# A two-layer encoder trunk: a token chunk in halves, earlier rest tokens, and three moved steps

## The chip, the cores and the metric

The kernel runs on 8 cores of one Trainium2 chip, cores 0 to 3 on one die and 4 to 7 on the other. The metric is the device time of the slowest core in microseconds, one launch. Each core has five engines with a queue each: TensorE (PE; its weight loads are PEld), VectorE (DVE), ScalarE (ACT), GpSimd (POOL) and SyncE (SP), which issues the transfers. The cores don't exchange anything.

## What is computed

Two layers of an encoder over 1024 tokens of width 1024, in float32. The first mixes by windowed grouped-query attention, the second by dilated attention in three groups; both also attend to 256 memory tokens. The reference, cut to its loop:

```python
for i in range(DEPTH):                       # DEPTH = 2
    if kind == 0:
        q, k, v, mq, gate = split_proj(x @ w_in_a[j], SPLIT_A)
        o_mix = mixer_a(...)                 # 12 heads, 4 key heads, |t - s| <= 128, sinks, rotary
    elif kind == 1:
        q, k, v, mq, gate = split_proj(x @ w_in_b[j], SPLIT_B)
        o_mix = mixer_b(...)                 # 3 groups of 12 heads, strides 1, 4, 16, rotary
    o_mem = memory_attention(to_heads(mq, MEM_HEADS), mem, w_mkv[i])   # 4 heads
    y = concat([o_mix, o_mem]) * silu(gate)
    x = layer_norm(ALPHA * x + y @ w_out[i], ln_g[i], ln_b[i])
```

## The kernel before, in words

**Split operands.** Every product is made of three matmuls (lines 1171 to 1173) over operands split in two: a high part, which ScalarE writes by a cast, and a low part, which VectorE writes as the difference (`less`, line 2081). So each piece of weights, chunk of tokens, key, probability and head output passes ScalarE and then VectorE before TensorE may use it; the semaphores `w_hi`/`w_lo`, `xT_hi`/`xT_lo`, `keys_hi`/`keys_lo` and `y_hi`/`y_lo` count them. All engines run their programs in order. The programs are loops over the same steps T, one written for each engine, and what stands ahead in a step goes first.

**Tokens.** A core owns 128 output rows. Its first layer takes 688 local tokens (`LOCAL`), and the other 448 of its 1136 columns (the "rest", `REST`) are needed only for some later units. The model width is eight chunks of 128 (`KC`). At the start, SP loads the local part of chunk 0 in two halves of 344 columns (`HL`) and the other chunks whole, with weight pieces of 512 KB in between (`load_x`, `load_piece`, lines 964 and 998 on). `X_PARTS` counts these parts: 9. `x_chunk` and `x_columns` (lines 744 and 754) say what a part is. ScalarE and VectorE split them in that order (`x_high_of` line 1728, `x_low_of` line 2272, and by `tokens_at` in the steps), and TensorE runs the first eight units chunk by chunk: 24 matmuls of 344 columns for each chunk, 12 for each half (lines 1348 on).

**Rest and memory keys.** From step 8 on TensorE makes the memory keys, one weight piece in two steps, and from step 24 the memory values, which first wait for the four keys of the first layer (`memory_values`, line 1386, `keys_lo` at 1391). The first unit of kind "k" comes at step 32. The eight rest parts are split at steps `REST_AT + REST_EVERY * k`, that is 9, 12, ... 30, and loaded into two buffers (`REST_STAGES`), so the load of part k waits for the split of part k - 2 (`load_rest`, line 969). Within a step ScalarE and VectorE take the rest part ahead of the key that is due (`keys_high` and `keys_low`, at steps 17, 19, 21 and 23 for the first layer).

**Weights.** A ring of three split pieces (`RING`) is filled two pieces ahead (`AHEAD`); the raw pieces have three buffers too. `weight_high` (line 1742) and `weight_low` (line 2088) split a piece.

**Output projection of layer 1.** Its 16 pieces are multiplied tile by tile: six token tiles, the last of 48 tokens and the others of 128, in the order `TILE_ORDER` (tile 5, then 0 to 4). The first six head outputs are multiplied early, for two tiles, in the last steps of the attention (`early_output`, line 1401: head e takes piece e // 2 and stands at steps `A_PROJ` + 0, 1, 2, 3, 5, 7); the third piece, `out_piece(AHEAD)`, is split at `A_PROJ + 3`. The last three pieces (`held`: 13, 14 and 15) are kept back, and each tile takes all three in turn, so tiles end one after another and their norms begin (lines 1448 on). A tile of 128 takes six matmuls of 512 columns for one piece and one half of the output columns.

**Second layer.** ScalarE's steps (`second_layer_steps`, line 2056) hold events (casts of turned probabilities and the like), evictions of finished units (`unit_out`, line 1763) and weight splits, in this order within a step.

Of the kernel before, what the change touches and what calls it, by code (L numbers as in the profile page):

```python
# [38 lines left out]
NE = D_INNER // P  # L39
# [7 lines left out]
KC = D // P  # L47
# [6 lines left out]
LOCAL = SPARSE + NEAR  # L54
# [26 lines left out]
X_PARTS = KC + 1  # L81
X_LOADS = (None,) * 7 + (0, 1)
X_STEPS = (None,) * 3 + (0, 1, 2, 3, 4, 5)
REST_AT, REST_EVERY = 9, 3
# [293 lines left out]
def encoder(nc, x_cols, x_rows, mem_cols, weights, rope_cos, rope_sin, own_cos, own_sin, mask_near,  # L378
            mask_far, mask_own, sink, ln_g, ln_b, identity, out):
    ctx = ExitStack()  # L380
    with ctx:
# [362 lines left out]
        def x_chunk(p):  # L744

            return max(p - 1, 0) if p < X_PARTS else p - X_PARTS

# [6 lines left out]
        def x_columns(p):  # L754

            return (slice(0, HL), slice(HL, LOCAL))[p] if p < 2 else (
                slice(0, LOCAL) if p < X_PARTS else slice(LOCAL, COLS))

# [194 lines left out]
        def _(sp):  # L953
# [11 lines left out]
            def load_x(p):  # L965
                if x_chunk(p) >= X_STAGES:
                    sp.wait_ge(xT_lo, x_chunk(p) - X_STAGES + 2)
                nc.sync.dma_start(x_source(p), x_cols[:, x_chunk(p), x_columns(p)]).then_inc(x_in[p], 16)
# [31 lines left out]
            load_x(2)  # L1000
            load_piece(1)
            load_x(3)
            load_piece(2)
            load_x(4)
            load_x(5)
            load_piece(3)
            load_x(6)
# [160 lines left out]
        def _(pe):  # L1168
# [16 lines left out]
            def project(U, unit, layer, step):  # L1185

                part = step - unit.first
                if part == 0:
                    pe.wait_ge(w_lo, unit.piece + 1)
                    if layer == 0 and unit.kind == "k" and unit.index == 0:  # L1190
                        pe.wait_ge(xT_lo, X_PARTS + KC)
                    if layer == 1 and U < UA + 2:
                        pe.wait_ge(*x1_low_done(LESS_ON_PE[-1], 1))
                        pe.wait_ge(*x1_low_done(LATE if unit.half else 2, 1))

                        pe.wait_ge(added, TOKEN_TILES + PLACE[[t for t in range(TOKEN_TILES) if (
                            TOKEN_TILES + t) % 8 == U % 2][0]] + 1)
                    elif U >= FIRST_UNITS + 2:
                        pe.wait_ge(*freed(U - 2))
# [139 lines left out]
            def first_projections(k):  # L1339
# [10 lines left out]
                for U, unit in units:  # L1350
                    if k > 0:
                        pe.wait_ge(xT_lo, k + 2)
                    elif U < 2:
                        pe.wait_ge(xT_lo, unit.half + 1)
# [71 lines left out]
            def first_output():  # L1426
# [20 lines left out]

                for n, t in enumerate(TILE_ORDER):
                    for m in range(PIECES_OUT_A - held, PIECES_OUT_A):
                        if n == 0:  # L1450
                            pe.wait_ge(w_lo, out_piece(m) + 1)
                        for j in range(2):
                            e = 2 * (m - per_half) + j
                            mm = branch_part(1, t, e, out_weights(m, j), False, e == NE - 1)
                        if t == LATE and m < PIECES_OUT_A - 1:
                            mm.then_inc(piece_done, 1)
# [266 lines left out]
        def _(act):  # L1723
# [136 lines left out]
            def first_layer_steps():  # L1860
# [4 lines left out]
                x_high_of(2)  # L1865
                weight_high(1)
                for T in range(A_STEPS):
# [35 lines left out]
                    if T == A_PROJ + 3:  # L1903
                        weight_high(out_piece(AHEAD))
# [152 lines left out]
            def second_layer_steps():  # L2057
                for T in range(B_STEPS + 1):
                    for key in events.get(("B", T - 1), ()):
                        event_high(key)  # L2060
                    due = at_step(T, "evict", 1)
                    if due is not None:
                        unit_out(*due, 1)
# [15 lines left out]
        def _(dve):  # L2079
# [132 lines left out]
            def first_layer_steps():  # L2212
# [5 lines left out]
                x_low_of(2)  # L2218
                weight_low(1)
                dve.wait_ge(zeroed, 2)  # L2220
                for T in range(A_STEPS):
# [47 lines left out]
                    if T == A_PROJ + 3:  # L2269
                        weight_low(out_piece(AHEAD))  # L2270
# [434 lines left out]
```

## Time and profile before

| | |
|---|---|
| median of 3 runs | 1010.71 us (1009.15 to 1024.72) |
| the profiled execution, its own time | 1010.3 us |
| its span, first to last instruction, on the slowest core | 1008.5 us |
| spans of the eight cores | 1003.7 to 1008.5 us |
| busy on the slowest core: PE, DVE, ACT | 994.5, 692.0, 462.5 us |
| DMA traffic of the core | 119.62 MB, mean 119 GB/s |

The span leaves 1.8 us of the profiled execution's time outside. The page and the rows are of one execution, taken on core 4, the slowest; rows of other cores say so. A row of the timeline has its start in the span, its length, engine and line, what it writes and reads, and in brackets the idle time of its engine ahead of it with what ended that. Matmuls overlap, so starts tell their pace and lengths do not.

### The profile page before, as it was taken

The page shows a single profiled execution, that of the slowest core. Times are in us where ns is not written, and L with a number is a line of the kernel's source. Part 1 is how long each engine was busy: PE and PEld are TensorE (multiplying, and loading weights), DVE is VectorE, ACT ScalarE, POOL GpSimd, SP SyncE. Part 2 cuts the span into 40 slices and gives each one's busy share as a digit, 9 for nine tenths or more (in the row PEclk, how much of TensorE's full clock was granted, in tenths as well). Part 3 has the DMA queues.
Part 4 walks back from the last instruction along what each step waited for, and adds up shares of the span by engine and source line. Part 5 has one row for each costly group of instructions (what it writes and reads, how often), then busy time and mean ns, then how long its engine had stood idle before and what let it go on. Part 6 is the DMA issues. An engine that isn't in the chain of part 4 may idle for free.

```text
span 1008.5 us, 16353 instructions; the slowest of 8 cores (1003.7 to 1008.5 us)
## 1 busy us (share of the span) xinstructions
PE 994.5 (99%) x6080; PEld 921.2 (91%) x6080; DVE 692.0 (69%) x1618; ACT 462.5 (46%) x956; POOL 21.2 (2%) x31
## 2 busy tenths in 40 slices
PE   8999999999999999999999999999999999999997
PEld 8988999999999999999987777899999999999985
DVE  4567557777676577657863334977777787777787
ACT  4554444543453354335543122375545455455554
POOL 0000000000000000000000001200000000000000
PEclk9999999999999999999999999999999999999999
DMA  9584122111111111122336542464444544334353
GB/s 253 160 235 136 56 78 71 45 54 57 57 57 57 57 45 69 44 76 85 112 121 199 178 150 88 154 216 140 144 132 143 167 148 148 145 126 126 125 167 126
DMA packets 37742, 119.62 MB, mean 119 GB/s; under 512 B 4528, under 2 KB 7088, under 8 KB 37664
## 3 DMA queue, kind: packets, MB, share of 16 engines
q1 hardware_dynamic: 37664, 118.58, 37.1%
q8 instruction: 49, 0.80, 0.3%
q14 instruction: 29, 0.24, 0.1%
HBM read 108.34 MB, written 10.04 MB: 117 GB/s over the span
## 4 chain that ended last, share of the span: by engine, by line
PE 89%; DVE 4%; DMA 2%; issue 2%; ACT 2%; POOL 1%; SPq 0%; DVEq 0%; ACTq 0%
PE proj L1171 18%; PE proj L1173 18%; PE proj L1172 18%; PE out L1172 4%; PE out L1173 4%; PE out L1171 4%; PE scores L1171 4%; PE scores L1173 4%; PE scores L1172 4%; PE turn L1252 3%; DMA work<-x_cols 2%; PE out L1659 1%; PE out L1278 1%; PE turn L1618 1%; DVE w_ops L2081 1%
## 5 line engine op out<-in xcount | busy, mean ns | idle before, releaser
L1171 PE MATMUL proj<-ops,w_ops 128*128 128x344 f32 (+2 forms) x928 | 311.6, 336 | 3.1 <-DVE ops L2081 2.8
L1173 PE MATMUL proj<-ops,w_ops 128*128 128x344 f32 (+2 forms) x928 | 305.9, 330 | 0.0
L1172 PE MATMUL proj<-ops,w_ops 128*128 128x344 f32 (+2 forms) x928 | 305.1, 329 | 0.0
L2081 DVE SCALAR_TENSOR_TENSOR w_ops<-raw,w_ops 128x1024 fp32r<-128x1024 f32 (+1 forms) x130 | 157.3, 1214 | 114.7 <-ACT w_ops L1756 109.2
L1756 ACT CAST w_ops<-raw 128x1024 fp32r<-128x1024 f32 (+1 forms) x129 | 134.6, 1047 | 126.1 <-PE turn L1418 43.7
L1171 PEld LDWEIGHTS proj<-ops,w_ops 128*128 128x128 f32 x928 | 174.7, 188 | 10.0 <-issue 4.4
L1173 PEld LDWEIGHTS proj<-ops,w_ops 128*128 128x128 f32 x928 | 174.5, 188 | 5.6
L1172 PEld LDWEIGHTS proj<-ops,w_ops 128*128 128x128 f32 x928 | 175.0, 189 | 5.0
L1828 ACT CAST ops<-turn 128x448 fp32r<-128x448 f32 (+3 forms) x96 | 35.5, 383 | 87.4 <-PE turn L1252 87.0
L1849 ACT ACTIVATE work<-work,soft 128x385 f32<-128x385 f32 (+2 forms) x96 | 56.9, 592 | 31.6 <-DVE soft L2116 29.2
L2108 DVE COPY work<-sinks_neg 128x1 f32<-128x1 f32 (+1 forms) x72 | 10.7, 149 | 71.8 <-PE scores L1173 71.7
L2081 DVE SCALAR_TENSOR_TENSOR ops<-turn,ops 128x448 fp32r<-128x448 f32 (+4 forms) x100 | 42.9, 440 | 8.9 <-ACT ops L1828 8.5
L1252 PE MATMUL turn<-ident,work 128*128 128x128 f32 (+2 forms) x276 | 45.8, 272 | 0.0
L2116 DVE CUSTOM_DVE_ANT_0 work<-scores,masks,sinks_neg 128x384 f32<-128x384 f32 (+1 forms) x72 | 43.7, 607 | 0.1
L1171 PE MATMUL scores<-kv,q_ops 128*128 128x256 f32 (+4 forms) x118 | 42.3, 358 | 0.3 <-DVE kv L2081 0.3
L2128 DVE TENSOR_SCALAR work<-work,soft 128x384 f32<-128x384 f32 (+2 forms) x96 | 38.9, 405 | 3.4
L2081 DVE SCALAR_TENSOR_TENSOR work<-work,trig 32x344 f32<-32x344 f32 (+1 forms) x80 | 39.7, 517 | 0.8
L1171 PE MATMUL out<-w_ops,ops 128*128 128x512 f32 x98 | 38.8, 396 | 0.0
L1173 PE MATMUL out<-w_ops,ops 128*128 128x512 f32 x98 | 38.6, 394 | 0.0
L1172 PE MATMUL out<-w_ops,ops 128*128 128x512 f32 x98 | 38.6, 394 | 0.0
L1172 PE MATMUL scores<-kv,q_ops 128*128 128x256 f32 (+4 forms) x118 | 36.4, 309 | 0.0
L1171 PE MATMUL proj<-w_ops,ops 128*128 128x512 f32 (+1 forms) x92 | 35.3, 384 | 0.4 <-ACT stage L1760 0.4
(307 smaller groups left out, 2018.9 us busy)
## 6 DMA issues: line engine op xcount, KB each, us to landing
raw<-weights SPq DMA_DIRECT2D x153, 512.0 KB, 4.0
work<-weights SPq DMA_DIRECT2D x14, 512.0 KB, 4.0
y_scratch<-work SPq DMA_DIRECT2D x16, 344.0 KB, 2.2
stage<-y_scratch SPq DMA_DIRECT2D x8, 344.0 KB, 3.6
work<-y_scratch SPq DMA_DIRECT2D x8, 344.0 KB, 3.6
work<-x_rows SPq DMA_DIRECT2D x1, 2560.0 KB, 11.9
x_scratch<-work SPq DMA_DIRECT2D x5, 512.0 KB, 3.2
work<-x_cols SPq DMA_DIRECT2D x7, 344.0 KB, 9.2
```

The lines of the kernel that those rows point to most:

```text
L1171: nc.tensor.matmul(dst, l[0], r[0], start=start, stop=False, **kw)
L1172: nc.tensor.matmul(dst, l[0], r[1], start=False, stop=False, **kw)
L1173: return nc.tensor.matmul(dst, l[1], r[0], start=False, stop=stop, **kw)
L1252: mm = nc.tensor.transpose(at_bank, a_s[n % 3][0:m, 1 + col:1 + col + P], ident[0:m, 0:m])
L1278: nc.tensor.matmul(OB[0][:, 0:2 * SPARSE].rearrange("p (a n) -> p a n", a=2), v[0], a_pT[0:keys, :, first:first + cols], start=c == 0, sto ...
L1756: nc.scalar.copy(w_half(n, 0, cols), raw_of(n)[:, cols]).then_inc(w_hi, 1)
L1828: cp = nc.scalar.copy(high, src)
L1849: nc.scalar.activation(s, s, ACT.Exp, bias=low[0:m, n % 4:n % 4 + 1], scale=-1.0, accum_out=zsum[0:m, n % 4:n % 4 + 1]).then_inc(exp_done, 1)
L2081: return nc.vector.scalar_tensor_tensor(out=dst, in0=a, scalar=1.0, in1=b, op0=ALU.mult, op1=op)
L2108: nc.vector.tensor_copy(s[0:m, 0:1], start)
L2116: nc.vector.tensor_tensor_reduce(s[0:m, 1:1 + keys], scores_b[0:m, col:col + keys], what, 1.0, start, ALU.add, ALU.min, low[0:m, n % 4:n % ...
L2128: nc.vector.tensor_scalar(p, p, z, None, ALU.mult).then_inc(p_done, 1)
```

## The change

1. Chunk 1 of the tokens is loaded and split in two halves too: `X_PARTS` becomes 10, the part numbers behind shift by one, and TensorE waits for each half.
2. `REST_EVERY` goes from 3 to 2, so the rest parts are split at steps 9, 11, ... 23, and each load of a rest part comes with them. The first half of the first "k" unit waits for the local tokens alone.
3. Pieces 13 and 14 of the first layer's output projection are multiplied over tiles 5 and 0 before piece 15; the other tiles are as before.
4. The split of the third output piece goes from step `A_PROJ + 3` to `A_PROJ + 5`, on ScalarE and VectorE.
5. In the second layer's projection steps ScalarE evicts a unit ahead of the events of the step.

```diff
--- before.py
+++ after.py
@@ -78,10 +78,10 @@
 X_STAGES, REST_STAGES = 6, 2
 REST = COLS - LOCAL
 
-X_PARTS = KC + 1
-X_LOADS = (None,) * 7 + (0, 1)
-X_STEPS = (None,) * 3 + (0, 1, 2, 3, 4, 5)
-REST_AT, REST_EVERY = 9, 3
+X_PARTS = KC + 2
+X_LOADS = (None,) * 8 + (0, 1)
+X_STEPS = (None,) * 4 + (0, 1, 2, 3, 4, 5)
+REST_AT, REST_EVERY = 9, 2
 CONSTANTS_AT, SPILL_AT = 24, 29
 
 
@@ -743,7 +743,9 @@
 
         def x_chunk(p):
 
-            return max(p - 1, 0) if p < X_PARTS else p - X_PARTS
+            if p >= X_PARTS:
+                return p - X_PARTS
+            return p // 2 if p < 4 else p - 2
 
         def x_arrived(p):
 
@@ -753,7 +755,7 @@
 
         def x_columns(p):
 
-            return (slice(0, HL), slice(HL, LOCAL))[p] if p < 2 else (
+            return (slice(0, HL), slice(HL, LOCAL))[p % 2] if p < 4 else (
                 slice(0, LOCAL) if p < X_PARTS else slice(LOCAL, COLS))
 
         def x_source(p):
@@ -964,7 +966,7 @@
 
             def load_x(p):
                 if x_chunk(p) >= X_STAGES:
-                    sp.wait_ge(xT_lo, x_chunk(p) - X_STAGES + 2)
+                    sp.wait_ge(xT_lo, 2 * (x_chunk(p) - X_STAGES + 1))
                 nc.sync.dma_start(x_source(p), x_cols[:, x_chunk(p), x_columns(p)]).then_inc(x_in[p], 16)
 
             def load_rest(k):
@@ -998,13 +1000,14 @@
             load_x(1)
             nc.sync.dma_start(raw[:, 0, HALF:D], weights[0, :, HALF:D]).then_inc(raw_in[0], 16)
             load_x(2)
+            load_x(3)
             load_piece(1)
-            load_x(3)
+            load_x(4)
             load_piece(2)
-            load_x(4)
             load_x(5)
+            load_x(6)
             load_piece(3)
-            load_x(6)
+            load_x(7)
             load_piece(4)
             for T in range(A_STEPS):
                 for n in splits.get(("A", T), ()):
@@ -1188,7 +1191,7 @@
                 if part == 0:
                     pe.wait_ge(w_lo, unit.piece + 1)
                     if layer == 0 and unit.kind == "k" and unit.index == 0:
-                        pe.wait_ge(xT_lo, X_PARTS + KC)
+                        pe.wait_ge(xT_lo, X_PARTS + (KC if unit.half else 0))
                     if layer == 1 and U < UA + 2:
                         pe.wait_ge(*x1_low_done(LESS_ON_PE[-1], 1))
                         pe.wait_ge(*x1_low_done(LATE if unit.half else 2, 1))
@@ -1348,10 +1351,10 @@
                 if k == KC - 1:
                     units.sort(key=lambda u: u[0])
                 for U, unit in units:
-                    if k > 0:
-                        pe.wait_ge(xT_lo, k + 2)
+                    if k > 1:
+                        pe.wait_ge(xT_lo, k + 3)
                     elif U < 2:
-                        pe.wait_ge(xT_lo, unit.half + 1)
+                        pe.wait_ge(xT_lo, 2 * k + unit.half + 1)
                     first = k % 2 * HALF + U // 2 * DH
                     mm = halves(BANKS[U][:, 0:HL], pair(w_of(n), slice(first, first + DH)),
                                 columns(unit, 0, k), k == 0, k == KC - 1)
@@ -1445,15 +1448,25 @@
                                 mm.then_inc(branch, 1)
                     mm.then_inc(branch if last else piece_done, 1)
 
+                def held_part(m, t):
+                    for j in range(2):
+                        e = 2 * (m - per_half) + j
+                        mm = branch_part(1, t, e, out_weights(m, j), False, e == NE - 1)
+                    return mm
+
+                for m in range(PIECES_OUT_A - held, PIECES_OUT_A - 1):
+                    pe.wait_ge(w_lo, out_piece(m) + 1)
+                    for t in TILE_ORDER[:2]:
+                        held_part(m, t)
+                pe.wait_ge(w_lo, out_piece(PIECES_OUT_A - 1) + 1)
                 for n, t in enumerate(TILE_ORDER):
-                    for m in range(PIECES_OUT_A - held, PIECES_OUT_A):
-                        if n == 0:
-                            pe.wait_ge(w_lo, out_piece(m) + 1)
-                        for j in range(2):
-                            e = 2 * (m - per_half) + j
-                            mm = branch_part(1, t, e, out_weights(m, j), False, e == NE - 1)
-                        if t == LATE and m < PIECES_OUT_A - 1:
-                            mm.then_inc(piece_done, 1)
+                    if n < 2:
+                        mm = held_part(PIECES_OUT_A - 1, t)
+                    else:
+                        for m in range(PIECES_OUT_A - held, PIECES_OUT_A):
+                            mm = held_part(m, t)
+                            if t == LATE and m < PIECES_OUT_A - 1:
+                                mm.then_inc(piece_done, 1)
                     if t == TOKEN_TILES - 1:
                         mm.then_inc(last_done, 1)
                     else:
@@ -1863,6 +1876,7 @@
                 x_high_of(1)
                 weight_high(0)
                 x_high_of(2)
+                x_high_of(3)
                 weight_high(1)
                 for T in range(A_STEPS):
                     if T == KEYS_AT:
@@ -1900,7 +1914,7 @@
                         sparse_rest(due[0])
                     for e in early_at(T, EARLY_SPLIT):
                         y_high(e)
-                    if T == A_PROJ + 3:
+                    if T == A_PROJ + 5:
                         weight_high(out_piece(AHEAD))
 
             def memory_high(i):
@@ -2056,10 +2070,12 @@
 
             def second_layer_steps():
                 for T in range(B_STEPS + 1):
+                    due = at_step(T, "evict", 1)
+                    if due is not None and T >= B_PROJ:
+                        unit_out(*due, 1)
                     for key in events.get(("B", T - 1), ()):
                         event_high(key)
-                    due = at_step(T, "evict", 1)
-                    if due is not None:
+                    if due is not None and T < B_PROJ:
                         unit_out(*due, 1)
                     group_out(T)
                     due = at_step(T, "split", 1)
@@ -2216,6 +2232,7 @@
                 x_low_of(1)
                 weight_low(0)
                 x_low_of(2)
+                x_low_of(3)
                 weight_low(1)
                 dve.wait_ge(zeroed, 2)
                 for T in range(A_STEPS):
@@ -2266,7 +2283,7 @@
                         rope(*due, 0)
                     for e in early_at(T, EARLY_SPLIT):
                         y_low(e)
-                    if T == A_PROJ + 3:
+                    if T == A_PROJ + 5:
                         weight_low(out_piece(AHEAD))
 
             def x_low_of(p):
```

The first place in the programs is ScalarE around the memory keys. `ops<-work` is the cast of a rest part, `kv<-proj` to `kv<-scores` those of the four keys of the first layer, `w_ops<-raw` a weight piece. Before:

```order
L1756 CAST w_ops<-raw 128x1024 [waits piece_done,raw_in0]
L1730 CAST ops<-work 128x448 [waits rest_in0]
L1916 CAST kv<-scores 128x256 [waits keys_done]
L1756 CAST w_ops<-raw 128x1024 [waits piece_done,raw_in1]
L1916 CAST kv<-scores 128x256 [waits piece_done]
L1730 CAST ops<-work 128x448 [waits rest_in1]
L1756 CAST w_ops<-raw 128x1024 [waits piece_done,raw_in2]
```

The rows of the changed program there, with the third and fourth key:

```order
L1769 CAST w_ops<-raw 128x1024 [waits piece_done,raw_in0]
L1743 CAST ops<-work 128x448 [waits rest_in0]
L1930 CAST kv<-scores 128x256 [waits keys_done]
L1769 CAST w_ops<-raw 128x1024 [waits piece_done,raw_in1]
L1743 CAST ops<-work 128x448 [waits rest_in1]
L1930 CAST kv<-scores 128x256 [waits piece_done]
L1769 CAST w_ops<-raw 128x1024 [waits piece_done,raw_in2]
```

Before, the fourth key's cast (the second `kv<-scores`) stands ahead of the sixth rest part, number 5; in the changed program all eight parts are ahead of it, and number 7 stands directly in front. VectorE's low parts stand in the same order.

The second place is ScalarE at the end of the first layer's attention: `ops<-turn` are turned probabilities, `ops<-stage` and `p_ops<-stage` a head output, `w_ops<-raw` the third output piece. Before:

```order
L1934 CAST ops<-stage 128x640 [waits y_in0]
L1935 CAST p_ops<-stage 128x48
L1756 CAST w_ops<-raw 128x1024 [waits unit_done,raw_in0]
L1828 CAST ops<-turn 128x3x128 [waits pv_done,t_ready]
L1828 CAST ops<-turn 128x2x64 [waits pv_done,t_ready]
L1828 CAST ops<-turn 64x64
L1934 CAST ops<-stage 128x640 [waits y_in1]
L1935 CAST p_ops<-stage 128x48
L1934 CAST ops<-work 128x640 [waits y_in2]
```

The same stretch of the changed program:

```order
L1948 CAST ops<-stage 128x640 [waits y_in0]
L1949 CAST p_ops<-stage 128x48
L1841 CAST ops<-turn 128x3x128 [waits pv_done,t_ready]
L1841 CAST ops<-turn 128x2x64 [waits pv_done,t_ready]
L1841 CAST ops<-turn 64x64
L1948 CAST ops<-stage 128x640 [waits y_in1]
L1949 CAST p_ops<-stage 128x48
L1769 CAST w_ops<-raw 128x1024 [waits unit_done,raw_in0]
L1948 CAST ops<-work 128x640 [waits y_in2]
```

The weight cast moved behind the turned probabilities and the next head output; VectorE's low part moved in the same way.

## Rows read from the trace of the kernel before

**Rows 1.** Page, part 1: busy us, share of the span, instructions of each engine.

```profile
PE 994.5 (99%) x6080; PEld 921.2 (91%) x6080; DVE 692.0 (69%) x1618; ACT 462.5 (46%) x956; POOL 21.2 (2%) x31
```

**Rows 2.** Cores: span and mean granted TensorE clock of cores 3 and 4.

```profile
core 3: 1007.0 us, clock 0.999
core 4: 1008.5 us, clock 0.997
```

**Rows 3.** Timeline, TensorE, core 4: start, us, instruction [idle before <-releaser].

```profile
12.06 0.62 PE L1171 MATMUL proj<-ops,w_ops 128*128 128x344 f32 x1 [1.96 <-DVE ops L2081]
75.18 0.47 PE L1171 MATMUL proj<-ops,w_ops 128*128 128x512 f32 x1 [0.68 <-DVE ops L2081]
515.07 0.30 PE L1171 MATMUL out<-ops,kv 128*128 128x128 f32 x1 [0.49 <-DVE ops L2081]
615.88 0.48 PE L1417 MATMUL scores<-w_ops,p_ops 128*96 128x512 f32 x1 [0.62 <-DVE w_ops L2081]
972.60 0.50 PE L1171 MATMUL proj<-w_ops,ops 128*128 128x512 f32 x1 [0.41 <-ACT stage L1760]
977.25 0.30 PE L1603 MATMUL turn<-ident,work 128*128 128x128 f32 x1 [0.32 <-DVE kv L2429]
```

**Rows 4.** Windows of TensorE, core 4: stretch, length, busy (x), granted clock.

```profile
12.20:15.30 3.10, 3.10 (x11) 0.50 1.01 302
```

**Rows 5.** Windows of TensorE, core 7, around its wait for the second chunk.

```profile
9.82:15.00 5.18, 3.53 (x22) 1.00 0.97 311
```

**Rows 6.** Timeline, core 4, second and third token chunk: ScalarE, VectorE, TensorE.

```profile
8.10 0.62 ACT L1756 CAST w_ops<-raw 128x512 fp32r<-128x512 f32 x1 [1.36 <-DMA raw<-weights]
10.24 0.76 ACT L1730 CAST ops<-work 128x688 fp32r<-128x688 f32 x1 [1.52 <-DMA work<-x_cols]
6.77 0.52 DVE L2081 SCALAR_TENSOR_TENSOR ops<-work,ops 128x344 fp32r<-128x344 f32 x1 [0.82 <-ACT ops L1730]
13.72 0.87 DVE L2081 SCALAR_TENSOR_TENSOR ops<-work,ops 128x688 fp32r<-128x688 f32 x1
17.48 0.32 PE L1171 MATMUL proj<-ops,w_ops 128*128 128x344 f32 x1
17.64 0.32 PE L1172 MATMUL proj<-ops,w_ops 128*128 128x344 f32 x1
```

**Rows 7.** DMA issues, 36 to 75 us, cores 5, 4, 3: median us to landing.

```profile
work<-x_cols SPq DMA_DIRECT2D x6, 224.0 KB, 4.1
work<-x_cols SPq DMA_DIRECT2D x6, 224.0 KB, 5.4
work<-x_cols SPq DMA_DIRECT2D x6, 224.0 KB, 6.0
```

**Rows 8.** Timeline, core 4: splits of rest tokens and keys, first memory value.

```profile
45.49 0.62 DVE L2081 SCALAR_TENSOR_TENSOR ops<-work,ops 128x448 fp32r<-128x448 f32 x1
62.57 0.41 DVE L2081 SCALAR_TENSOR_TENSOR kv<-scores,kv 128x256 fp32r<-128x256 f32 x1
61.30 0.37 ACT L1916 CAST kv<-scores 128x256 fp32r<-128x256 f32 x1
73.81 0.57 ACT L1730 CAST ops<-work 128x448 fp32r<-128x448 f32 x1 [3.46 <-DMA work<-x_cols]
63.13 0.47 PE L1171 MATMUL scores<-w_ops,ops 128*128 128x512 f32 x1
```

**Rows 9.** Timeline, core 4, around 515 us: ScalarE, VectorE, TensorE.

```profile
511.56 1.06 ACT L1756 CAST w_ops<-raw 128x1024 fp32r<-128x1024 f32 x1
515.64 0.73 ACT L1934 CAST ops<-work 128x640 fp32r<-128x640 f32 x1
513.24 1.22 DVE L2081 SCALAR_TENSOR_TENSOR w_ops<-raw,w_ops 128x1024 fp32r<-128x1024 f32 x1
515.84 0.39 PE L1171 MATMUL proj<-w_ops,ops 128*128 128x512 f32 x1
```

**Rows 10.** Timeline, core 4, ScalarE: the eviction at 972 us.

```profile
972.10 0.44 ACT L1760 COPY stage<-proj 128x344 f32<-128x344 f32 x1
```

## The prediction, made before the run

> **What bounds the kernel now.** I read the page's busy times first: TensorE is busy for 994.5 us of the 1008.5 us span [rows 1]. So only an idle stretch of TensorE, or a stretch at the lower clock, can be won or lost. The spans of the cores come next: core 4 is the last, core 3 is 1.5 us ahead of it [rows 2]. The time is that of the slowest core, so what core 4 gains counts only as far as core 3 follows. Then I read the timeline of TensorE on core 4 and took the rows that have idle time in front [rows 3]: 1.96 us at 12.06, waiting for the low half of the second token chunk; 0.68 us at 75.18, for the last columns of the rest of the tokens; 0.49 us at 515.07, for VectorE's low half of turned probabilities; 0.62 us at 615.88, for a weight piece of the output projection; 0.41 us at 972.60, for ScalarE's eviction, and 0.32 us at 977.25, for VectorE. Every edit of the change has one of these rows as its address. The granted clock is the last view: on core 4 it is 0.50, the lower of the two levels (1.2 GHz), right behind the 1.96 us wait [rows 4]; core 7 has a wait of 1.65 us in 5.18 us (3.53 us busy) and stays at 2.4 GHz [rows 5].
>
> I make the sum on core 4, against the profiled execution's own 1010.3 us (span 1008.5 and 1.8 around it), which is 0.4 below the median of the runs shown; so it stands for that median too.
>
> **Second chunk in halves.** ScalarE's cast at 8.10 is released by the transfer issued just ahead of the chunk and the one at 10.24 by the chunk itself [rows 6], so the first half lands between these two; I take the middle, 9.17. VectorE needs 0.52 for a half and 0.87 for a whole [rows 6]; ScalarE's 0.76 for a whole gives 0.45 for a half in proportion, an estimate. The low half is ready at 9.17 + 0.45 + 0.52 = 10.14, TensorE was free at 12.06 - 1.96 = 10.10, so some 0.2 us of the wait stay. The second half is ready at 10.24 + 0.45 + 0.52 = 11.2, ahead of its use at 10.3 + 12 x 0.16 = 12.2 (two matmuls of this stage start 0.16 apart [rows 6]). The chunk's 24 matmuls end at 10.3 + 3.8 = 14.1. Now the third chunk is late: its low half starts at 13.72 and takes 0.87 [rows 6], so TensorE goes on at 14.6 to 14.7, where before it began this chunk at 17.48 [rows 6]. That is -2.8 us on core 4, of which 12 matmuls at the lower clock are (3.10/11 - 0.16) x 12 = 1.5 [rows 4]. Bounds: if the first half lands at 8.10, the third chunk is late all the same, -2.9; if it lands only with the second at 10.24, TensorE starts at 11.3 after a 1.2 us wait, and reaches the third chunk at 16.6 if the clock falls as before, -0.9.
>
> The Trainium skill (DMA: Bandwidth & Descriptors, section on the anatomy of one DMA) puts a fixed cost of about 2.0 us on each DMA next to its bytes, measured on the GpSimd path, which speaks against halving: by it (an estimate) a half would land only some 0.4 us ahead of the whole, and the sum would be nearer the -0.9 end. The trace only has the halves of the first chunk, ahead of which nothing is queued; no run here shows them behind other transfers.
>
> **First keys on local tokens, rest every two steps.** The 0.68 us wait goes: the last rest columns are split 7 steps earlier and the first key unit waits for them only in its second half: -0.7. But the rest units now pass through the same two stage buffers in two steps each, where they had three. Rest 1, 3, 5 and 7 share one buffer, and each load waits for the split before it. A load takes 5.4 us from issue to landing on core 4, 4.1 on core 5, 6.0 on core 3 [rows 7]; the split takes 0.57 on ScalarE and 0.62 on VectorE [rows 8]. From the end of rest 1's split, 45.49 + 0.62 = 46.1, rest 7 lands at 46.1 + 3 x 5.4 + 2 x 1.19 = 64.7. What is queued behind it matters: in the new order ScalarE takes rest 7 ahead of the cast of the fourth key, in the same step, and both engines run in order. So the key's cast (0.37) ends at 64.7 + 0.57 + 0.37 = 65.6; VectorE does the rest's low half to 65.9 and then the key's, 0.41, to 66.3. Before, that low half ended at 62.57 + 0.41 = 62.98 and TensorE began the memory values, which wait for all four keys, at 63.13 without idle time [rows 8]. So a new wait of 66.3 - 63.0 = 3.3 us stands here (what the front gains moves both sides). Bounds: nothing with 4.1 us landings, where the chain ends at 62.4, and 5.1 with 6.0. The rests share the queue with weights more densely than before, so I stay with 3.3, the price of core 4's own row.
>
> **Held pieces over two tiles.** Piece 13 now has tile 0's six matmuls behind tile 5's, ahead of piece 14; they cover the 0.62 us: -0.6. Tile 5 is finished later by as much as tile 0's two pieces, but its norm comes behind tile 0's, which ends earlier, so I see nothing late. Bounds 0 and -0.6.
>
> **Weight split moved.** Before, VectorE's 1.22 us weight half at 513.24 stands ahead of the turned probabilities and makes the 0.49 us [rows 3, 9]; it goes. But the moved split is that of the third output piece, and the fifth early output head, which TensorE does at 515.84 [rows 9], waits for it. In the new order ScalarE's cast stands where the row at 515.64 is [rows 9], behind the y casts: 515.64 + 1.06 = 516.7, and VectorE's 1.22 behind it ends at 517.9. TensorE, 0.49 earlier, would be there at 515.35: a wait of 2.6. Net +2.1 on every core, since the same steps run on each. Bounds: 0 if both engines could do it right at 513.3 to 515.3, which the order excludes; -0.5 if TensorE did not need that piece; +2.6 if the 0.49 stays.
>
> **Eviction moved.** The 0.41 us goes; the next wait, 0.32 at 977.25, is on VectorE, whose work doesn't get shorter, so most comes back there: -0.1. Bounds -0.4, and +0.4 if the copy's 0.44 us [rows 10] pushes the three casts behind it.
>
> **Clock.** The new waits of 3.3 and 2.6 us are longer than the 1.96 us that was followed by 1.5 us lost on core 4. Core 7's shorter wait lost nothing. Bounds for two places: 0 and 3.0; I take one fall, +1.5, since the row nearest to these waits is core 4's.
>
> The Trainium skill (TensorE: Matmul & The Clock Gate, section What's actually happening) says that the throttled state is the default and that activity lifts it. Rows 4 agree, rows 5 do not show it; by the rule both new waits would cost, and the sum would be 1.5 higher.
>
> **Sum.** -2.8 + 3.3 - 0.7 - 0.6 + 2.1 - 0.1 + 1.5 = +2.7, so 1010.3 + 2.7 = 1013.0.
>
> **Rivals.** *A: the rests land in time.* The new wait at the memory values vanishes where a round, landing plus 1.19, stays under some 5.5 us, so landings of about 4.3 us or less. Core 5 has 4.1, cores 4 and 3 haven't [rows 7], but the front shifts transfers, and this median is from a stretch with other loads. Without that wait and without a clock fall the sum is -2.8 - 0.7 - 0.6 + 2.1 - 0.1 = -2.1: 1008.2, faster than before, so the other side of my forecast. 28%.
>
> *B: the clock falls twice, and core 3 leads.* Core 3 has the longest landings, so 5.1 us at the memory values, and less to win in front, as its mean clock of 0.999 leaves no room for a fall like core 4's [rows 2]. With 1007.0 + 1.8 = 1008.8, a front of some -1.0 (core 4's -2.8 without the clock's 1.5 and some waiting), -0.7, +5.1, +1.4 for the three later places and 1.5 or 3.0 for the clock, it ends at 1015.1 to 1016.6: 1016.0. For it: the waits are the longest in the kernel. Against: core 7's wait left the clock up. 20%.
>
> *C: the halves don't do what they say*, as both land with the whole: the front gives -0.9, and the sum is 1014.9. For it: the transfer queue is deep at that time. Against: VectorE was idle for 0.82 us ahead of the second half of the first chunk at 6.77 [rows 6], so those two came apart. 10%.
>
> *D: the moved split costs nothing*, as the fifth head isn't reached before the split is done. The sum loses 2.6 and the fall: 1013.0 - 2.6 - 1.5 = 1008.9. The working above speaks against it. 7%.
>
> **How the numbers follow.** The forecast, one new wait of each kind and one fall of the clock, has 35%; with A to D that is 100%. A alone reaches 1008, A with D 1008.2 - 2.6 = 1005.6, so the range begins at 1006; B ends it, at 1017. A measurement of this kernel can tell about 2%, 20 us, from no change; no case comes near it, as all edits together move less than 8 us, so "same" has nearly all of the chance and I leave 0.01 for each end.
>
> **What would show it.** Right: a wait of 2 to 4 us on the first memory value near 60 to 66 us, named for VectorE's key; a wait of about 2.6 us near 515 on VectorE's weight half; no waits at 615; a wait under 0.6 us at the second chunk, and one near 0.5 at the third. Wrong: no idle time at the first memory value, an uninterrupted 515, or a granted clock of 1.00 behind both waits on the slowest core.

## The result, and the profile after

On the first occasion the changed kernel took 1028.58 us (median of six executions, 1027.71 to 1028.83), the kernel before 1010.22: a ratio of 1.0182 (95% interval 1.016 to 1.0204), and outside the range of the prediction. On two later occasions, on two chips, the same kernel took 1015.33 and 1014.76 us, against 1008.92 and 1008.83 before: ratios of 1.0061 (1.0048 to 1.0074) and 1.0053 (1.0040 to 1.0067). The first number can only be understood with this: in each of those six executions two or four cores ran at a lower mean clock (in the profiled one at 0.81 for some 158 us), which the kernel before did in 12 of 77 executions on the later occasions and the changed one in 1 of 11 there, and the ratios of the later occasions leave such executions out. So the change costs 0.5 to 0.6% there, and the other 13 us of the first number came on the first occasion alone.

The page of the first execution shows where those 13 us lie; its slices are 25.7 us each, on core 7.

```profile
PE   9999999999999999999989999999999999999997
PEclk8888888999999999999989999999999999999999
```

TensorE is busy nearly everywhere, so no wait can hold 13 us. The second row shows it: the granted clock is below 9 tenths in the first seven slices. The list of cores says who else has that:

```profile
core 0: 1012.2 us, clock 0.996
core 4: 1008.6 us, clock 0.998
core 5: 1013.0 us, clock 0.994
core 6: 1024.8 us, clock 0.967
core 7: 1026.8 us, clock 0.966
```

Cores 6 and 7 are 12 us behind the rest, at 0.967 and 0.966. Core 4, at 0.998, is the fastest and has the span of before [rows 2]. The windows of core 7 (stretch, length, busy, granted clock) give the beginning and the end:

```profile
9.00:11.00 2.00, 2.00 (x15) 1.00 0.99 285
11.20:16.00 4.80, 4.37 (x25) 0.81 0.99 307
100.00:150.00 50.00, 50.00 (x276) 0.81 0.15 46
170.40:200.00 29.60, 29.60 (x199) 1.00 0.24 66
```

Until 11 us the clock is at its upper level (2.4 GHz), then at 0.81 to beyond 150 us, and at the upper level again from 170. In the 50 us from 100 on cores 0 to 5 start 314 to 320 matmuls and core 7 starts 276, so the pace falls to some 0.87, by less than the clock. The wait that the change took away stood at 10 to 12 us [rows 3]; that was reason enough to suspect the halves, and the first experiments are about that.

On core 4, which kept its clock, the rows that answer to those of before are these (idle time in brackets):

```profile
10.41 0.40 PE L1174 MATMUL proj<-ops,w_ops 128*128 128x344 f32 x1
14.38 0.40 PE L1174 MATMUL proj<-ops,w_ops 128*128 128x344 f32 x1
63.18 0.47 PE L1174 MATMUL scores<-w_ops,ops 128*128 128x512 f32 x1 [3.10 <-DVE kv L2097]
516.63 0.50 PE L1174 MATMUL proj<-w_ops,ops 128*128 128x512 f32 x1 [2.73 <-DVE w_ops L2097]
977.03 0.30 PE L1616 MATMUL turn<-ident,work 128*128 128x128 f32 x1 [0.69 <-DVE kv L2446]
986.63 0.33 PE L1631 MATMUL turn<-ident,work 128*128 128x128 f32 x1 [0.52 <-DVE work L2097]
```

The 1.96 us of [rows 3] is gone, the chunk begins at 10.41 in place of 12.06. The third chunk begins at 14.38 and not at 17.48 [rows 6]. The 0.68 at 75 and the 0.62 at 615 are gone as well. New are 3.10 us at 63 and 2.73 us at 516, and at 977 stands 0.69 where 0.41 and 0.32 stood, with 0.52 at 987 where before had 0.26. ScalarE and VectorE show what makes the two new ones. Around the memory values:

```profile
61.48 0.56 ACT L1743 CAST ops<-work 128x448 fp32r<-128x448 f32 x1 [1.23 <-DMA work<-x_cols]
61.95 0.36 ACT L1930 CAST kv<-scores 128x256 fp32r<-128x256 f32 x1
62.08 0.62 DVE L2097 SCALAR_TENSOR_TENSOR ops<-work,ops 128x448 fp32r<-128x448 f32 x1 [0.56 <-ACT ops L1743]
62.62 0.42 DVE L2097 SCALAR_TENSOR_TENSOR kv<-scores,kv 128x256 fp32r<-128x256 f32 x1
```

ScalarE waits 1.23 us for the last rest part to land, casts it, and only then casts the fourth key; VectorE's two low halves follow in the same order, and TensorE begins behind the second. Loads of a rest part took this on core 4 (median us to landing, again from 36 to 75 us), against 5.4 us before [rows 7]:

```profile
work<-x_cols SPq DMA_DIRECT2D x6, 224.0 KB, 5.0
```

At 516 us the moved split:

```profile
514.27 1.05 ACT L1769 CAST w_ops<-raw 128x1024 fp32r<-128x1024 f32 x1
515.35 1.22 DVE L2097 SCALAR_TENSOR_TENSOR w_ops<-raw,w_ops 128x1024 fp32r<-128x1024 f32 x1
```

The cast stands behind the y casts, VectorE's half runs from 515.35 to 516.57, and TensorE's early head begins at 516.63.

### The profile page after: what moved, and what is told of

Its sections match the earlier page's. It is cut to its first block, busy times and chain, and to the rows that moved or that the text cites. A ratio compares the mean times of both kernels' runs of the same rounds, so it can differ in the third digit from the quotient of the medians.

```text
span 1026.8 us, 16356 instructions; the slowest of 8 cores (1008.6 to 1026.8 us)
## 1 busy us (share of the span) xinstructions
PE 1012.6 (99%) x6080; PEld 939.8 (92%) x6080; DVE 693.3 (68%) x1619; ACT 463.6 (45%) x957; POOL 21.1 (2%) x31
## 4 chain that ended last, share of the span: by engine, by line
PE 90%; DVE 4%; DMA 2%; ACT 1%; issue 1%; POOL 1%; SPq 0%; DVEq 0%; ACTq 0%
PE proj L1174 18%; PE proj L1176 18%; PE proj L1175 18%; PE out L1176 4%; PE out L1175 4%; PE out L1174 4%; PE scores L1174 4%; PE scores L1176 4%; PE scores L1175 4%; PE turn L1255 3%; DMA work<-x_cols 2%; PE out L1672 1%; PE out L1281 1%; PE turn L1631 1%; PE turn L1603 1%
## 5 line engine op out<-in xcount | busy, mean ns | idle before, releaser
L1174 PE MATMUL proj<-ops,w_ops 128*128 128x344 f32 (+2 forms) x928 | 315.4, 340 | 1.1 <-DVE ops L2097 0.8
L1176 PE MATMUL proj<-ops,w_ops 128*128 128x344 f32 (+2 forms) x928 | 309.8, 334 | 0.0
L1175 PE MATMUL proj<-ops,w_ops 128*128 128x344 f32 (+2 forms) x928 | 309.0, 333 | 0.0
L1174 PEld LDWEIGHTS proj<-ops,w_ops 128*128 128x128 f32 x928 | 178.7, 193 | 7.6 <-issue 1.9
L1176 PEld LDWEIGHTS proj<-ops,w_ops 128*128 128x128 f32 x928 | 178.6, 192 | 5.7
L1175 PEld LDWEIGHTS proj<-ops,w_ops 128*128 128x128 f32 x928 | 179.0, 193 | 5.1
```

The source lines that it names most:

```text
L1174: nc.tensor.matmul(dst, l[0], r[0], start=start, stop=False, **kw)
L1175: nc.tensor.matmul(dst, l[0], r[1], start=False, stop=False, **kw)
L1176: return nc.tensor.matmul(dst, l[1], r[0], start=False, stop=stop, **kw)
```

## Experiments

Times are medians of all executions; ratios are to the kernel before on the same chip, with 95% intervals. The kernel before took 1009.15, 1008.92 and 1008.83 us on the three occasions of these twelve runs (1 to 4, 5 to 8, 9 to 12), each on another chip.

**1. The halves alone.** Part 1 of the change on the kernel before:

```diff
-X_PARTS = KC + 1
+X_PARTS = KC + 2
...
+            load_x(3)
             load_piece(1)
...
-                    if k > 0:
-                        pe.wait_ge(xT_lo, k + 2)
+                    if k > 1:
+                        pe.wait_ge(xT_lo, k + 3)
```

> Only the second token chunk in halves (part 1 of the change) on the kernel before. Theory H (the halves take away the wait near 10 us, and then some cores get a granted clock of 0.81 from about 11 to 169 us, some 16 us lost): 1021 to 1026 us in nearly every execution, two or more cores with a mean clock near 0.967, the others with spans of 1003 to 1007. Theory C (that stretch comes and goes with the chip's condition, whatever the kernel): about 1007 to 1009 us, and the stretch no oftener than in the kernel before on the same chip.

1008.27 us, ratio 0.9992 (0.9983 to 1.0001), and no core below a mean clock of 0.997 in any of 11 executions. H falls: halves alone bring no stretch at 0.81. They also gain only 0.9 us, not 2.8, a first piece of what the sum had wrong; the interval just reaches no change.

**2. All but the halves.** Parts 2 to 5 of the change, of which two are shown, on the kernel before:

```diff
-REST_AT, REST_EVERY = 9, 3
+REST_AT, REST_EVERY = 9, 2
...
-                    if T == A_PROJ + 3:
+                    if T == A_PROJ + 5:
```

> Parts 2 to 5 of the change without the halves. By the sum of the prediction without its first term: 1010.3 + 3.3 - 0.7 - 0.6 + 2.1 - 0.1 = 1014.3, and 1015.8 with one fall of the clock behind a new wait. Theory H: no stretch at 0.81 in most executions, so 1013 to 1017. Theory C: as often as in the changed kernel, so about 1028.

1015.69 us, ratio 1.0063 (1.0050 to 1.0076): 6.5 us above the kernel before on that chip, where the sum had 4.0 to 5.5. With the halves it is 6.4 and 5.9 on two other chips (runs 5 and 12), so beside the other parts their gain hardly shows. No core was below a mean clock of 0.992, and the 1028 of theory C didn't come. Without the halves the front wait still stands, on core 1:

```profile
12.23 0.40 PE L1171 MATMUL proj<-ops,w_ops 128*128 128x344 f32 x1 [2.07 <-DVE ops L2093]
```

and the lower level follows it, as on core 4 before:

```profile
12.20:18.20 6.00, 5.97 (x28) 0.72 0.98 312
```

**3. Halves, but TensorE waits for both** (against the changed kernel).

```diff
-                        pe.wait_ge(xT_lo, 2 * k + unit.half + 1)
+                        pe.wait_ge(xT_lo, 4 if k else unit.half + 1)
```

> The changed kernel, in which TensorE waits for both halves of the second chunk before it begins it; loads and splits stay in halves. A wait of about 1 to 1.4 us near 10 us comes back. If the wait that went is what brings the stretch at 0.81 (H): rare, 1013 to 1017 us. If it is the transfers or splits in halves, or the chip's condition (C): still in nearly every execution, 1027 to 1030.

1015.39 us, ratio 1.0057 (1.0043 to 1.0072). The wait was smaller than expected, 0 to 0.83 us; the longest, on core 0:

```profile
11.23 0.40 PE L1174 MATMUL proj<-ops,w_ops 128*128 128x344 f32 x1 [0.83 <-DVE ops L2097]
```

In run 2, on the same chip with the chunk whole, the eight cores waited 0.96 to 2.07 us. So both low halves together are ready not long after TensorE is free, and much of the wait goes without an early start on the first half. The time lies where H had it and not where C had it, but that doesn't raise H, which run 1 had taken down: C's number took the stretch of the first occasion for granted, and it didn't come on this chip in nearly every execution of any kernel.

**4. The parts that gain.** Halves, first key unit on local tokens, rest every three steps, held pieces, eviction; no moved split:

```diff
-REST_AT, REST_EVERY = 9, 2
+REST_AT, REST_EVERY = 9, 3
...
-                    if T == A_PROJ + 5:
+                    if T == A_PROJ + 3:
```

(against the changed kernel)

> Halves, the first key unit's wait for local tokens alone with the rest parts still every three steps, held pieces and eviction; the weight split stays where it was. By the prediction's terms 1010.3 - 2.8 - 0.7 - 0.6 - 0.1 = 1006.1 on cores that keep their clock, and no waits of over 1 us near 63 or 515 us. Theory H: the stretch at 0.81 all the same, so 1019 to 1023 us for the kernel. Theory C: 1005 to 1008.

1006.91 us, ratio 0.9979 (0.9970 to 0.9988): faster than both kernels, and the lowest median of this study. Its spans lie close together; the last and the first core are:

```profile
core 1: 1004.8 us, clock 0.998
core 4: 1003.1 us, clock 0.998
```

**5. The changed kernel again**, with no edit.

> The changed kernel itself once more. The first four runs showed the stretch at 0.81 in none of 11 executions with the halves alone, so H as first put has fallen. H2 (the halves and the other parts together bring the stretch, on any chip): 1026 to 1029 us, two or more cores with a mean clock near 0.967. C (the stretch was of the time and chip on which the first six executions were taken): 1013 to 1016 us, as the cores that kept their clock had spans of 1008.6 to 1014.6 there, with waits near 63 and 515 us on each core.

1015.33 us, ratio 1.0061 (1.0048 to 1.0074). One of six executions had cores at a lower mean clock (1075.32 us). On this chip C holds and H2, which says on any chip, falls.

**6. Rest parts every three steps** (against the changed kernel).

```diff
-REST_AT, REST_EVERY = 9, 2
+REST_AT, REST_EVERY = 9, 3
```

> The changed kernel with the rest parts every three steps again; the first key unit's first half still waits for local tokens alone. The prediction's second term says the wait near 63 us (2.1 to 4.0 us) goes and no wait comes near 75 us: 3.3 less, and up to 1.5 less by the clock behind it, so some 1009 to 1011 us. Rival: the loads are late anyway and the wait moves to the second half of the key unit near 78 us: 1013 to 1015.

1010.45 us, ratio 1.0017 (1.0009 to 1.0026), 4.9 us below the changed kernel. On core 1 the waits are

```profile
60.92 0.47 PE L1174 MATMUL scores<-w_ops,ops 128*128 128x512 f32 x1 [0.65 <-DVE kv L2097]
514.39 0.80 PE L1174 MATMUL proj<-w_ops,ops 128*128 128x512 f32 x1 [2.73 <-DVE w_ops L2097]
```

The wait at 63 has shrunk to 0.65 us, the longest of all cores. On most cores 0.2 to 0.6 us come back near 75 us, on core 5 1.71 us, ahead of the first scores and not of the key unit; the time is that of the first theory, and the rival falls.

**7. The weight split back at its old step** (against the changed kernel).

```diff
-                    if T == A_PROJ + 5:
+                    if T == A_PROJ + 3:
```

(on ScalarE and VectorE)

> The changed kernel with the weight split at its old step. The wait of 2.73 us near 515 us goes and the one of 0.49 us comes back: 2.2 less, and up to 1.5 less by the clock, so some 1010 to 1013 us. Rival (the split had nothing to do with it, the fifth early head waits for its y): no difference to the changed kernel.

1010.76 us, ratio 1.0026 (1.0003 to 1.0050), 4.6 us below the changed kernel. On core 2:

```profile
63.98 0.47 PE L1174 MATMUL scores<-w_ops,ops 128*128 128x512 f32 x1 [3.99 <-DVE kv L2097]
516.01 0.30 PE L1174 MATMUL out<-ops,kv 128*128 128x128 f32 x1 [0.49 <-DVE ops L2097]
```

The 2.73 us is gone and 0.49 is back, as the step said.

**8. Gains without halves** (on the kernel before, with the eviction and held pieces cut short here).

```diff
-                        pe.wait_ge(xT_lo, X_PARTS + KC)
+                        pe.wait_ge(xT_lo, X_PARTS + (KC if unit.half else 0))
...
+                def held_part(m, t):
...
+                    if due is not None and T >= B_PROJ:
+                        unit_out(*due, 1)
```

> The kernel with the wait for local tokens alone (rest every three steps), held pieces and eviction, without the halves: 0.7 + 0.6 + 0.1 below the kernel before, so 1.4 us below it. With the halves it was 1006.9; if the halves give what the halves alone gave (0.9 us), this is 1007.8.

1007.54 us, ratio 0.9989 (0.9980 to 0.9998): 1.4 below the kernel before, the sum of the three terms. But the gain isn't made where the first term had it. The wait of the key unit is gone, and on seven of the eight cores TensorE waits 0.3 to 2.0 us ahead of the first scores instead, the longest on core 5, where ScalarE waits 4.28 us for the last rest part with casts of `kv` queued behind it:

```profile
71.26 0.57 ACT L1740 CAST ops<-work 128x448 fp32r<-128x448 f32 x1 [4.28 <-DMA work<-x_cols]
75.92 0.36 PE L1171 MATMUL scores<-kv,q_ops 128*128 128x256 f32 x1 [1.99 <-DVE kv L2093]
```

The kernel before has 0.3 to 0.9 us there on four cores, the changed kernel, whose rest parts are all split by then, none.

**9. The key ahead of the rest part** (against the changed kernel).

```diff
+                    if keys_evicted_at(T) is not None:
+                        keys_high(*keys_evicted_at(T))
                     for p in tokens_at(T):
                         x_high_of(p)
...
-                    if keys_evicted_at(T) is not None:
-                        keys_high(*keys_evicted_at(T))
```

(and the same with the low halves on VectorE)

> The changed kernel, in which ScalarE and VectorE take the key that is due ahead of the rest part of the same step. If the wait near 63 us is made by the queue (the fourth key's cast stands behind rest part 7, which has not landed), the fourth key now stands behind part 6 and a weight piece only: the wait of 2.1 to 4.0 us becomes some 1.1 us (from one core's rows: part 6 cast at 57.4, weight cast to 59.1, key's low half to 60.9, TensorE free at 59.9), so 1012 to 1014 us. Rival (the key itself is late on TensorE, or the weights): no difference to the changed kernel, 1015.3.

1012.11 us, ratio 1.0029 (1.0018 to 1.0039). On core 2 the fourth key's cast at 59.89 now stands ahead of the last rest part, which still waits 1.50 us for its transfer, and TensorE waits 1.30 us, on other cores up to 1.43:

```profile
59.89 0.36 ACT L1930 CAST kv<-scores 128x256 fp32r<-128x256 f32 x1
61.75 0.57 ACT L1743 CAST ops<-work 128x448 fp32r<-128x448 f32 x1 [1.50 <-DMA work<-x_cols]
61.72 0.47 PE L1174 MATMUL scores<-w_ops,ops 128*128 128x512 f32 x1 [1.30 <-DVE kv L2097]
```

**10. Three buffers for the rest parts** (against the changed kernel, the work area made 80 columns wider to hold them).

```diff
-X_STAGES, REST_STAGES = 6, 2
+X_STAGES, REST_STAGES = 6, 3
```

> The changed kernel with three stage buffers for the rest parts in place of two, so that each load is issued six steps ahead of its split and not four. If the two buffers make the chain (landing plus split, four times in a row), the wait near 63 us goes, and the fall of the clock behind it: as with every three steps, 1010 to 1011.5 us. Rival (the transfers of that stretch are simply too dense, so landings get longer): a wait over 1 us stays, 1012 to 1015.

1010.83 us, ratio 1.0017 (1.0008 to 1.0026), the time of every three steps. What is left at the memory values is, on core 2 and nearly the same on all others,

```profile
60.83 0.47 PE L1174 MATMUL scores<-w_ops,ops 128*128 128x512 f32 x1 [0.57 <-DVE kv L2097]
```

about the length of the rest part's low half (0.62) that still stands ahead of the key on VectorE. Each load is issued earlier and takes longer, 5.3 to 6.4 us (medians of the cores, 36 to 75 us) against 4.4 to 5.3 in the changed kernel, and the long wait goes all the same. So the length of a landing by itself is not the cause; the chain through two buffers is.

**11. The gains without the moved eviction** (against the kernel of run 4).

```diff
-                    due = at_step(T, "evict", 1)
-                    if due is not None and T >= B_PROJ:
-                        unit_out(*due, 1)
                     for key in events.get(("B", T - 1), ()):
                         event_high(key)
-                    if due is not None and T < B_PROJ:
+                    due = at_step(T, "evict", 1)
+                    if due is not None:
                         unit_out(*due, 1)
```

> Halves, first key unit on local tokens with the rest every three steps, and held pieces; the eviction stays behind the events. The prediction had 0.1 us for the moved eviction; the rows of the changed kernel have 0.70 and 0.52 us of waits near 977 and 987 where the kernel before has 0.41, 0.32 and 0.26, so it may be worth nothing: 1006.6 to 1007.2, against 1006.9 with it.

1007.34 us, ratio 0.9982 (0.9972 to 0.9992). With the eviction it was 0.9979: no difference that the intervals can tell.

**12. The changed kernel a third time**, with no edit.

> The changed kernel a third time. C (no stretch at 0.81 belongs to the kernel): 1014.3 to 1016.4 us as on the second occasion. If the stretch belongs to the kernel on some chips: 1026 to 1029 in nearly every execution.

1014.76 us, ratio 1.0053 (1.0040 to 1.0067), 1013.78 to 1015.29, and no core below a mean clock of 0.992: again as C has it.

## Why the prediction was right or wrong

**The time and the range.** 1028.58 lies outside 1006 to 1017. The step that failed is the one on the clock: it knew only the lower of the two levels, for some 3 us behind a wait, and the rows of before had nothing else to read. A stretch of 158 us at 0.81 that costs 13 to 16 us was no term and no rival. Runs 1, 5 and 12 show that neither the halves nor the whole change bring it on the chips of the later occasions; why all six executions of the first occasion had it stays open. One of the six of the kernel before took 1024.72 us, so the kernel may have had a part in it on that chip; no run shows it or excludes it. The Trainium skill (TensorE: Matmul & The Clock Gate, section Seeing it yourself) has a peak-current limiter that takes a whole die to 13/16 of the clock, 81.2%, once three of its cores run dense matmuls, and holds it while the load lasts. The level agrees with the 0.81 of the rows. The rest doesn't: cores 4 and 5 of the same die kept 0.998 and 0.994, the stretch ended at 170 us under the same load, and most executions with eight busy cores have none. One execution of the kernel before, of 1134.53 us, is as the page has it, with mean clocks of 0.813 to 0.816 on the four cores of a die. For the rest the measurement decides, as by the rule as it stands every execution of either kernel would be slower. Against the same kernel without that stretch, 1015.33 and 1014.76 us, the range holds, but the sum of +2.7 us is too small: measured are +6.4 and +5.9. Two of its terms were mis-sized, the front and the short falls of the clock, as follows.

**Halves in front: -2.8 predicted, -0.9 measured** (run 1). The mechanism came as told: the first half starts without a long wait, and the third chunk is late instead, by 0.2 to 0.9 us on the cores that show it. On core 4 of the first execution the chunk's split is this:

```profile
9.05 0.48 ACT L1743 CAST ops<-work 128x344 fp32r<-128x344 f32 x1
9.75 0.51 DVE L2097 SCALAR_TENSOR_TENSOR ops<-work,ops 128x344 fp32r<-128x344 f32 x1
13.36 0.88 DVE L2097 SCALAR_TENSOR_TENSOR ops<-work,ops 128x688 fp32r<-128x688 f32 x1 [0.24 <-ACT ops L1743]
```

The low half of the third chunk begins at 13.36 and ends at 14.24, TensorE goes on at 14.38; the prediction had 14.6, and rival C falls as a mechanism. That its -0.9 is the measured number is luck. 1.5 of the 2.8 us was the clock that fell on core 4 in that one execution of before; without it core 4 would have ended level with core 3. On the other seven cores the wait was at most 1.65 us and no fall followed it. In the median execution of before on the chip of run 1 the last core has 1007.4 us at a mean clock of 0.998, so probably no such fall, and there was less to win. The size was taken from an execution that wasn't typical in just this place.

By the estimate from the Trainium skill (DMA: Bandwidth & Descriptors, section on the anatomy of one DMA) a half would land 0.4 us ahead of the whole. Where both casts were released by their transfers, on ten cores of the changed kernel's three profiles, they stand 0.7 to 1.5 us apart, and there the measurement decides against the estimate. Where the second cast follows the first without a wait the rows can't tell. The first chunk's halves, which the prediction has with nothing queued ahead, stand behind half a weight piece in the program. On core 7 of run 5:

```profile
8.13 0.48 ACT L1743 CAST ops<-work 128x344 fp32r<-128x344 f32 x1 [0.61 <-DMA work<-x_cols]
9.66 0.48 ACT L1743 CAST ops<-work 128x344 fp32r<-128x344 f32 x1 [1.05 <-DMA work<-x_cols]
```

**First keys and rest: +3.3 for the wait, measured 2.0 to 4.0** on all cores but those at 0.81. Right in mechanism, place and size: the last rest part was to land at 64.7, which is 61.6 with the 3.1 us that the front gained on core 4, and its cast began at 61.48. Run 9 shows that the key's place behind the last rest part is more than half of the wait, run 10 that the chain through two buffers makes that part late. Rival A falls, as the landings of 4.3 us or less that it needs came on no core: the medians were 4.4 to 5.3 us in the three profiles of the changed kernel.

**The wait for local tokens, held pieces, eviction: -0.7 - 0.6 - 0.1**, together -1.4 predicted and measured (run 8, interval 0.2 to 2.0). That the sum fits so well is in part luck, as with the rest every three steps the first wait moves on to the first scores; it takes the early rest parts to be rid of it. The 0.62 us of the held pieces is gone. The eviction's share is nothing that run 11 can tell: VectorE is the next to be waited for, as said.

**Weight split: a wait of 2.6 predicted, 2.73 measured** on every core, net 2.24 in waits. Rival D falls.

**Clock: +1.5 predicted, about twice that measured.** Taking away one of the two waits gave 4.9 and 4.6 us by medians, 4.4 and 3.5 by ratios (runs 6 and 7), where the waits alone are some 3 and 2.2. The granted clock behind them accounts for the rest, as the rows of one execution show. On core 0 of run 5, the last core of that execution, the two waits

```profile
62.75 0.47 PE L1174 MATMUL scores<-w_ops,ops 128*128 128x512 f32 x1 [2.96 <-DVE kv L2097]
517.75 0.80 PE L1174 MATMUL proj<-w_ops,ops 128*128 128x512 f32 x1 [2.73 <-DVE w_ops L2097]
```

were both followed by the lower level, in the 6 us behind each:

```profile
62.80:68.80 6.00, 6.00 (x20) 0.72 0.68 202
517.80:523.80 6.00, 6.00 (x18) 0.50 0.17 55
```

0.28 and 0.50 of 6 us are lost there, 1.7 and 3.0 us. Core 7 of the same execution, with a wait no shorter at the second place and 2.63 us at the first, lost nothing and ended 4.5 us earlier:

```profile
62.40 0.47 PE L1174 MATMUL scores<-w_ops,ops 128*128 128x512 f32 x1 [2.63 <-DVE kv L2097]
```

```profile
62.40:68.40 6.00, 6.00 (x26) 1.00 0.82 236
515.80:521.80 6.00, 5.99 (x30) 1.00 0.42 121
```

Of the 16 cores of runs 5 and 12, nine had the fall behind the first wait and eleven behind the second. In both runs the last core had both. The prediction took one fall, as one core would; rival B, with two falls at 1.5 each, gave 1016, +5.7, and was nearest. Its falls came, its premise didn't: core 3 was to wait 5.1 us at the memory values and to end last, and on the first occasion it waited 2.48 us and core 7 was last. The Trainium skill (TensorE: Matmul & The Clock Gate, section What's actually happening) says that the throttled state is the default and activity lifts it, and that the watching of activity runs free and isn't reset when a kernel starts. The trace agrees with the first wherever the lower level follows a wait. The second would fit that the same wait of 2.73 us was followed by it on eleven cores and not on five; no run here shows it by itself. For the last core the page's rule, read as both new waits costing, was the better one.

With front at -0.9 and the clock at some +3 the sum is -0.9 + 3.3 - 0.7 - 0.6 + 2.2 + 3.0 = +6.3, against +6.4 and +5.9. The +3 is partly read from the same times, so this shows that the terms are enough and not that each is exact.

## What to carry to other kernels

When a step is moved to free one wait, look up who needs its product next: the split moved by two steps removed 0.49 us and cost 2.73, as the semaphore that the fifth early head waits for tells ahead of any run. Before a chain of loads through few buffers is sped up, add landing and split for one round and set it against the time of a round; if it doesn't fit, whatever stands behind it in the queue is late. A term read from one execution of the slowest core has to be held against the other cores, and what happens on some of eight cores by chance is likely to have happened on the one that ends last, as in both profiles here.

## What was not expected of the hardware

A granted clock of 0.81, neither of the two levels that the rows of before show, for 158 us on two cores of a die at once, while the two others of that die kept the upper level but for a short fall on core 5 behind its wait at 63 us; TensorE was busy throughout the 2 us ahead of it. And waits of much the same length with and without a fall of the clock behind them: 3.70 us on core 4 of run 12 cost nothing, 2.07 us on core 1 of run 2 cost 1.7 us.
